# Three weight matrices of an encoder layer kept in HBM with gaps between their row groups

## The chip, the cores and the metric

The kernel runs on all 8 cores of one Trainium2 chip, as one program on each core with its own copy of every input. Each core computes 32 of the 256 tokens, and no core talks to another. The metric is the time on the device of the slowest core, in microseconds; the median of 3 runs of the kernel before is 779.9 us (779.02 to 779.91).

## The reference

One layer of an encoder in float32, with 256 tokens of width 2048. Neighbourhood attention and gated linear attention are left out here but for the products around them:

```python
h = layer_norm(x, ln_emb_g, ln_emb_b)
z = h @ w_in + b_in
...
y_a = neighbourhood_attention(na_q, na_k, na_v, na_rpb) @ w_proj_a
y_b = gated_linear_attention(...) @ w_proj_b
merged = sigmoid(gate_a) * y_a + sigmoid(gate_b) * y_b
h = layer_norm(2 ** 0.25 * h + merged @ w_out, ln_a_g, ln_a_b)
ple = (p @ w_ple) * sigmoid(h @ w_ple_gate)
q = h @ peer_wq
# 8 heads: the top 16 of 128 keys in each of two halves, then the top 16 of their 256 pairs
expert, gate = top_pairs(q, peer_sub_keys)
y_c = sum_e gate_e * gelu(h . peer_u[expert_e]) * peer_v[expert_e]
h = layer_norm(2 ** 0.25 * h + y_c + ple, ln_b_g, ln_b_b)
```

w_out, peer_wq and w_ple_gate are 2048 x 2048 each, 16.78 MB in float32. peer_u and peer_v have 16,384 rows of 2048.

## The kernel before, in words

Every core reads all weights from its HBM and multiplies them with its own tokens. The weights come as a stream of tiles. A tile is 128 partitions x 2048 float32 in SBUF (1024 KB). For w_out, peer_wq and w_ple_gate tile k is rows 128 k to 128 k + 127 of the matrix, one contiguous stretch of HBM, and each matrix has 16 such tiles. The tiles of w_in were put together on the host, so that they too are contiguous.

`_stream` (called once, as `STREAM`) lays down one order of all tiles: first the tiles of w_in with w_proj_b among the last of them, then `LATE` = w_proj_a, w_out, peer_wq, w_ple_gate, w_ple. SyncE (SP) issues this order from the block at the head of the program: for each position it waits until the slot is free (`tile_used`), asks `source` for the destination and the source, and issues one DMA (L397). The slots are a ring of `RING` = 9 tiles, so up to nine tiles are under way or waiting to be used.

```python
if pos >= RING:
    sp.wait_ge(tile_used, pos - RING + 1)
dst, src = source(m, k)
sp.dma_start(dst, src).then_inc(landed[pos % RING], 16)
```

TensorE (PE) goes through the same order. `arrive` waits until a tile has landed, `light` multiplies it with the core's 32 tokens, in four matmuls of 512 columns (the profile counts twice as many records), and counts `tile_used` up. All matmuls stand under the helper's line L452. Around the matrices of the change:

- ahead of w_out stands the merging of the two attentions, behind its last tile the first of the two layer norms (VectorE and ScalarE), which gives the rows that peer_wq and w_ple_gate are multiplied with;
- the product with peer_wq is turned behind w_ple_gate's tile 0 (`pq_turned`), and the key scores come behind its tile 1 (`key_scores`). From them VectorE takes the top-k (L1260 to L1300);
- GpSimd (POOL) then gathers rows of peer_u (L425) and later of peer_v (L443) with indirect DMAs, 128 rows of 8 KB each, 32 of each table. The buffers are ring slots that are free again and some tiles that are used no more. The first gathers run beside the last tiles of w_ple_gate and w_ple; VectorE multiplies the rows of peer_u with the token (L1422), PE sums those of peer_v;
- the last layer norm and the store follow.

On the host, `_shared` makes the arrays that all cores are given, among them w_out, peer_wq and w_ple_gate as they are; `kernel` turns them into the program's inputs, with the shapes that `_shared` gave them.

Of the kernel before, what the change touches and what calls it, by code (L numbers as in the profile page):

```python
# [24 lines left out]
P = 128  # L25
D = 2048
T = 256
OWN = T // CORES
KC = D // P
# [66 lines left out]
AT = {tile: n for n, tile in enumerate(STREAM)}  # L96
# [62 lines left out]
def encoder_layer(nc, x_in, consts, vectors, folded, na_bias, w_in, w_rank, decay_up,  # L159
# [4 lines left out]
    with ExitStack() as ctx:  # L164
# [64 lines left out]
        rows = xn[:, D:2 * D]  # L229
# [53 lines left out]
        def slot(pos, a=0, b=TILE, p0=0, p1=P):  # L283
            s = pos % RING * TILE
            return ring[p0:p1, s + a:s + b]
# [81 lines left out]
        @block.sync  # L367
        def _(sp):
            def source(m, k):

                whole = {"pa": w_proj_a, "pb": w_proj_b, "wo": w_out, "wq": peer_wq, "pg": w_ple_gate, "ple": w_ple}
                if m in whole:
                    return slot(AT[m, k]), whole[m][k * P:(k + 1) * P, :]
                if m in IN_AT:
                    return slot(AT[m, k]), w_in[IN_AT[m] + k]
                if m == "rank":
                    return slot(AT[m, k], 0, KC * 64), w_rank

                return slot(AT[m, k], 0, GLA_K, 32 * k, 32 * (k + 1)), decay_up[k]

            for tt in range(BLOCKS):
                for half in range(2):
                    a = tt * D + half * (D // 2)
                    sp.dma_start(xn[:, a:a + D // 2],
                                 x_in[2 * tt + half]).then_inc(x_landed[2 * tt + half], 16)
            sp.dma_start(const[:, 0:K_SAME], consts[:, 0:K_SAME]).then_inc(ident_landed, 16)
            sp.dma_start(vec[:], vectors).then_inc(ident_landed, 16)
            for r in range(4):
                sp.dma_start(fold[32 * r:32 * r + FOLD, :], folded[r]).then_inc(fold_landed, 16)
            for pos, (m, k) in enumerate(STREAM):  # L390
                if (m, k) == ("up", 0):
                    sp.dma_start(const[:, K_SAME:K_COLS], consts[:, K_SAME:K_COLS]).then_inc(tables_landed, 16)
# [6 lines that stand above are left out]
            sp.wait_ge(out_ready, 1)  # L399
            sp.dma_start(out, tmp[:]).then_inc(out_stored, 16)  # L400
            sp.wait_ge(out_stored, 16)
# [1083 lines left out]
    return c  # L1485


def _shared(a):

    import numpy as np  # L1490

    w, b = a["w_in"][0], a["b_in"][0]
    w_rank = np.zeros((D, 64), w.dtype)
    up = np.zeros((2, 32, GLA_K), w.dtype)
    vectors = np.zeros((P, V_COLS), b.dtype)
    for d, x in enumerate(("f", "b")):
        at = C_LR + d * RANK
        w_rank[:, 32 * d:32 * d + RANK] = w[:, at:at + RANK]
        vectors[32 * d:32 * d + RANK, V_RANK] = b[at:at + RANK]

        vectors[32 * d + RANK, V_RANK] = 1.0
        up[d, :RANK] = a["gla_gk_up_" + x][0]
        up[d, RANK] = a["gla_gk_bias_" + x][0]
    vectors[:, V_GAIN:V_GAIN + KC] = a["ln_emb_g"].reshape(KC, P).T
    vectors[:, V_SHIFT:V_SHIFT + KC] = a["ln_emb_b"].reshape(KC, P).T
    vectors[:, V_GK:V_GK + KB] = b[C_GK:C_GK + GLA_K].reshape(KB, P).T
    vectors[:, V_NK:V_NK + KB] = b[C_NK:C_NK + NA_W].reshape(KB, P).T
    vectors[:, V_NV:V_NV + KB] = b[C_NV:C_NV + NA_W].reshape(KB, P).T
    q = np.concatenate([b[C_GQ:C_GQ + GLA_K].reshape(FOLD, -1), b[C_NQ:C_NQ + NA_W].reshape(FOLD, -1)], axis=1)
    tables = {"a_g": a["ln_a_g"], "a_b": a["ln_a_b"],  # L1510
              "b_g": a["ln_b_g"], "b_b": a["ln_b_b"], "norm": np.tile(a["gla_norm_g"].reshape(-1), FOLD),
              "gg": b[C_GG:C_GG + D], "ga": b[C_GA:C_GA + D], "gb": b[C_GB:C_GB + D], "gv": b[C_GV:C_GV + D], "q": q}
    folded = np.zeros((4, FOLD, 3 * FW), b.dtype)
    for n, name in enumerate(FOLDED):
        folded[n % 4, :, n // 4 * FW:(n // 4 + 1) * FW] = tables[name].reshape(FOLD, FW)
    tiles = []
    for m, at in IN_COLS.items():
        rows = D // TILES_OF[m] // P
        cols = D // rows
        tiles.append(w[:, at:at + cols].reshape(TILES_OF[m], rows, P, cols).transpose(0, 2, 1, 3).reshape(-1, P, D))  # L1520
    return {"vectors": vectors, "folded": folded, "w_in": np.concatenate(tiles),
            "w_rank": w_rank.reshape(KC, P, 64).transpose(1, 0, 2).reshape(P, KC * 64), "decay_up": up,
            "w_proj_a": a["w_proj_a"][0], "w_proj_b": a["w_proj_b"][0], "w_out": a["w_out"][0], "w_ple": a["w_ple"][0],
            "peer_wq": a["peer_wq"][0], "w_ple_gate": a["w_ple_gate"][0],
            "keys": a["peer_sub_keys"][0].reshape(HP, NKEYS, P).transpose(2, 0, 1).reshape(P, HP * NKEYS),
            "peer_u": a["peer_u"][0], "peer_v": a["peer_v"][0]}

# [39 lines left out]
```

## Time and profile before

| | |
|---|---|
| median of 3 runs | 779.9 us |
| the profiled execution, time on the device | 778.95 us |
| its span (slowest core, core 3) | 777.0 us |
| spans of the 8 cores | 771.6 to 777.0 us |
| bytes moved by DMA on core 3 | 256.17 MB |
| DMA issues for each of w_out, peer_wq and w_ple_gate | 16 of 1024.0 KB |

The page gives one execution on the slowest core, cut into 40 slices of 19.4 us. "DMA" is the mean busy share of the core's 16 DMA engines in tenths, "GB/s" what they moved. A window is a stretch of the span; for each engine it gives the busy time and the number of instructions, then the clock granted to PE as a share of full speed, the busy share of the DMA engines, and their rate. The chain is the work that ended last, followed back from the end. Times from issue to landing hold the wait in the queue behind earlier tiles.

### The profile page before, as it was taken

To read this page: it belongs to the slowest core of one execution; us is meant where nothing else is said; L and a number is where in the kernel's file an instruction comes from. 1 tells how busy PE (TensorE), PEld (TensorE's weight loads), DVE (VectorE), ACT (ScalarE), POOL (GpSimd) and SP (SyncE) were. 2 spreads that over 40 slices of the span, in tenths; PEclk is the share of its full clock that TensorE was granted. 3 is DMA by queue.
4 is the path that set the end of the run, shared out by engine and by line. 5 is a ranking of instruction groups with operands and counts; after the bars stand their busy time and mean duration, and the time that the engine had idled before them with its cause. 6 is when DMAs were issued, how large, how long until landed. Compare 5 with 4: busy or idle time off the path is not lost.

```text
span 777.0 us, 7069 instructions; the slowest of 8 cores (771.6 to 777.0 us)
## 1 busy us (share of the span) xinstructions
PE 529.0 (68%) x3083; PEld 236.4 (30%) x3083; DVE 172.6 (22%) x332; ACT 67.7 (9%) x119; POOL 103.8 (13%) x71
## 2 busy tenths in 40 slices
PE   2899999786997788777755656866555160087665
PEld 2436564453685422222100001101023060071000
DVE  4112000003120010000000001004848998710001
ACT  2144111000020020010000000101020000010000
POOL 0000000000000000000000000000061578936300
PEclk9969999988998999889555665656576555557555
DMA  8999999999999999999999999999999999999971
GB/s 259 338 346 340 333 348 342 340 334 342 345 343 342 331 341 344 348 333 340 345 341 338 337 337 346 345 336 337 342 343 334 324 338 345 347 332 333 342 293 62
DMA packets 36558, 256.17 MB, mean 330 GB/s; under 512 B 4695, under 2 KB 4823, under 8 KB 5879
## 3 DMA queue, kind: packets, MB, share of 16 engines
q1 hardware_dynamic: 27056, 190.93, 72.2%
q0 software_dynamic: 9472, 64.80, 24.2%
q8 instruction: 24, 0.39, 0.2%
q14 instruction: 6, 0.05, 0.0%
HBM read 259.18 MB, written 0.26 MB: 334 GB/s over the span
## 4 chain that ended last, share of the span: by engine, by line
DMA 57%; PE 26%; DVE 10%; ACT 3%; POOL 2%; issue 2%; SPq 0%; DVEq 0%; POOLq 0%; ACTq 0%
PE psum L452 25%; DMA weight_ring<-w_in 22%; DMA x_normed<-peer_v,expert_index_once 8%; DMA weight_ring<-w_out 7%; DMA weight_ring<-peer_u,expert_index 6%; DMA weight_ring<-w_ple_gate 3%; DMA weight_ring<-w_proj_a 3%; DMA weight_ring<-peer_wq 3%; DMA weight_ring<-w_proj_b 3%; DVE weight_ring L1422 2%; POOL weight_ring L425 2%; DMA vector_table<-vectors 1%; DVE decay_logs L1092 1%; PE psum L468 1%; DVE decay_logs L1097 1%
## 5 line engine op out<-in xcount | busy, mean ns | idle before, releaser
L452 PE MATMUL psum<-weight_ring,h_features 128*32 128x256 f32 (+2 forms) x832 | 117.0, 548 | 18.2 <-DMA weight_ring<-w_in 18.2
L452 PE MATMUL psum<-h_features,weight_ring 128*128 128x160 f32 (+2 forms) x544 | 110.2, 365 | 15.1 <-DMA weight_ring<-w_in 15.1
L452 PE MATMUL psum<-weight_ring,transposed_a 128*32 128x512 f32 x384 | 79.3, 922 | 47.8 <-DMA weight_ring<-w_ple_gate 22.4
L452 PEld LDWEIGHTS psum<-h_features,weight_ring 128*128 128x128 f32 (+1 forms) x544 | 95.5, 203 | 36.8 <-DMA weight_ring<-w_in 20.4
L452 PE MATMUL psum<-decay_logs,decays 128*128 128x32 f32 (+2 forms) x160 | 30.1, 378 | 63.8 <-DVE decay_logs L1414 47.0
L452 PEld LDWEIGHTS psum<-weight_ring,h_features 128*32 128x32 f32 (+1 forms) x832 | 32.6, 125 | 89.0 <-issue 56.4
L1422 DVE SCALAR_TENSOR_TENSOR weight_ring<-weight_ring,x_normed 128x2048 f32<-128x2048 f32 x24 | 54.6, 2291 | 11.3 <-DMA weight_ring<-peer_u,expert_index 11.2
L452 PEld LDWEIGHTS psum<-decay_logs,decays 128*128 128x128 f32 (+1 forms) x160 | 29.7, 288 | 67.2 <-issue 48.8
L425 POOL DMA_INDIRECT x_normed<-peer_u,expert_index x4 | 6.6, 1640 | 322.5 <-DVE expert_index L1300 321.7
L425 POOL DMA_INDIRECT weight_ring<-peer_u,expert_index x24 | 42.8, 1783 | 32.0 <-DVE weight_ring L1422 26.1
L452 PE MATMUL psum<-weight_ring,expert_weight_sel 128*32 128x512 f32 x168 | 35.1, 943 | 17.1 <-DMA weight_ring<-peer_v,expert_index_once 16.0
L452 PE MATMUL psum<-weight_ring,transposed_b 128*32 128x512 f32 x128 | 27.9, 974 | 19.7 <-DMA weight_ring<-w_out 19.0
L452 PEld LDWEIGHTS psum<-weight_ring,transposed_a 128*32 128x32 f32 x384 | 9.9, 132 | 102.3 <-DMA weight_ring<-w_ple_gate 36.8
L443 POOL DMA_INDIRECT weight_ring<-peer_v,expert_index_once x21 | 26.9, 1282 | 24.9 <-PE psum L452 20.9
L412 POOL DMA_DIRECT2D x_normed<-keys x1 | 0.5, 538 | 174.5 <-PE psum L452 174.5
L452 PE MATMUL psum<-weight_ring,na_out_t 128*32 128x512 f32 x64 | 14.6, 1001 | 10.7 <-DMA weight_ring<-w_proj_a 10.7
L1115 DVE TENSOR_SCALAR keys_by_feature<-psum,vector_table 128x256 f32<-128x256 f32 (+1 forms) x8 | 2.9, 428 | 79.5 <-PE psum L452 79.5
L452 PE MATMUL psum<-constants,decay_logs 128*128 128x288 f32 (+1 forms) x96 | 19.9, 349 | 0.9 <-DVE decay_logs L1097 0.9
L452 PE MATMUL psum<-weight_ring,decays 128*32 128x512 f32 x128 | 16.3, 598 | 6.1 <-DMA weight_ring<-w_in 6.1
L452 PEld LDWEIGHTS psum<-weight_ring,expert_weight_sel 128*32 128x32 f32 x168 | 4.5, 133 | 45.0 <-DMA weight_ring<-peer_v,expert_index_once 39.3
L1437 DVE SCALAR_TENSOR_TENSOR folded_sum<-residual,psum 128x512 f32<-128x512 f32 x1 | 0.7, 689 | 74.5 <-PE psum L452 74.5
L452 PEld LDWEIGHTS psum<-weight_ring,transposed_b 128*32 128x32 f32 x128 | 3.3, 138 | 43.0 <-DMA weight_ring<-w_out 40.6
(224 smaller groups left out, 370.0 us busy)
## 6 DMA issues: line engine op xcount, KB each, us to landing
weight_ring<-w_in SPq DMA_DIRECT2D x104, 1024.0 KB, 22.2
weight_ring<-w_proj_b SPq DMA_DIRECT2D x16, 1024.0 KB, 25.4
weight_ring<-w_out SPq DMA_DIRECT2D x16, 1024.0 KB, 26.5
weight_ring<-peer_wq SPq DMA_DIRECT2D x16, 1024.0 KB, 25.8
weight_ring<-w_ple_gate SPq DMA_DIRECT2D x16, 1024.0 KB, 26.2
weight_ring<-w_proj_a SPq DMA_DIRECT2D x8, 1024.0 KB, 26.6
x_normed<-x_in SPq DMA_DIRECT2D x4, 512.0 KB, 7.8
weight_ring<-w_ple SPq DMA_DIRECT2D x2, 1024.0 KB, 40.2
```

The costliest lines, as they stand in the source:

```text
L412: pool.dma_start(key_t, keys).then_inc(keys_landed, 16)
L425: pool.indirect_dma_start(out=rows_slot(n), out_offset=None, in_=peer_u, in_offset=bass.IndirectOffsetOnAxis(ap=experts[:, g:g + 1], axis= ...
L443: pool.indirect_dma_start(out=rows_slot(n), out_offset=None, in_=peer_v, in_offset=bass.IndirectOffsetOnAxis(ap=experts_v[:, g:g + 1], axi ...
L452: return pe.matmul(dst, lhs, rhs, start=start, stop=stop, skip_group_check=True)
L468: ins = pe.transpose(bank(c // 2, c % 2 * T + tt * P, c % 2 * T + (tt + 1) * P), xn[:, a:a + P], ident)
L1092: dve.tensor_scalar(logs[:, d * half:(d + 1) * half], ps[:, 0:half], 0.0, None, ALU.min).then_inc(z_min, 1)
L1097: dve.tensor_tensor(v, v, logs_abs[:, d * half:(d + 1) * half], ALU.subtract).then_inc(logs_ready, 1)
L1115: ins = dve.tensor_scalar(dst[:, fb * step:fb * step + tokens], bank(fb // 2, o, o + tokens), column(at + fb), None, ALU.add)
L1422: dve.scalar_tensor_tensor(out=rows_slot(g), in0=rows_slot(g), scalar=1.0, in1=rows, op0=ALU.mult, op1=ALU.mult, accum_out=hidden[:, g:g + ...
L1437: ins = dve.scalar_tensor_tensor(out=cur[:], in0=rest[:], scalar=1.0, in1=bank(LIGHT_BANK["y"]), op0=ALU.mult, op1=ALU.add, accum_out=smal ...
```

## The change

w_out and peer_wq are given as 16 tiles of 16 groups, a group being 8 rows (64 KB) in one piece and a gap behind it: 128 floats (512 bytes) for w_out, 1152 floats (4608 bytes) for peer_wq. w_ple_gate is given as 16 tiles of 128 rows with 128 floats (512 bytes) behind each row. `source` reads them without the gaps, for w_out and peer_wq as a source of three dimensions (16 groups, 8 rows, 2048), for w_ple_gate as rows at a distance of 8704 bytes. The destination is the same slot as before. The gaps hold zeros; they are laid on the host.

```diff
             def source(m, k):
 
-                whole = {"pa": w_proj_a, "pb": w_proj_b, "wo": w_out, "wq": peer_wq, "pg": w_ple_gate, "ple": w_ple}
+                whole = {"pa": w_proj_a, "pb": w_proj_b, "ple": w_ple}
+                apart = {"wo": w_out, "wq": peer_wq, "pg": w_ple_gate}
+                if m in apart:
+                    rows = apart[m][k][:, 0:D * (apart[m].shape[2] // D)]
+                    return slot(AT[m, k]), rows.rearrange("i (j n) -> i j n", n=D) if apart[m].shape[1] < P else rows
                 if m in whole:
                     return slot(AT[m, k]), whole[m][k * P:(k + 1) * P, :]
...
+def _apart(w, rows, gap):
+
+    import numpy as np
+
+    w = w.reshape(KC, P // rows, rows * D)
+    return np.concatenate([w, np.zeros((KC, P // rows, gap), w.dtype)], axis=2)
...
-            "w_proj_a": a["w_proj_a"][0], "w_proj_b": a["w_proj_b"][0], "w_out": a["w_out"][0], "w_ple": a["w_ple"][0],
-            "peer_wq": a["peer_wq"][0], "w_ple_gate": a["w_ple_gate"][0],
+            "w_proj_a": a["w_proj_a"][0], "w_proj_b": a["w_proj_b"][0], "w_out": _apart(a["w_out"][0], 8, P), "w_ple": a["w_ple"][0],
+            "peer_wq": _apart(a["peer_wq"][0], 8, D // 2 + P),
+            "w_ple_gate": _apart(a["w_ple_gate"][0], 1, P),
```

KC is 16, P is 128, D is 2048.

## Rows read from the trace of the kernel before

**Rows 1.** The page: span, DMA share and rate in 40 slices, the queue of SP.
```profile
span 777.0 us, 7069 instructions; the slowest of 8 cores (771.6 to 777.0 us)
...
DMA  8999999999999999999999999999999999999971
GB/s 259 338 346 340 333 348 342 340 334 342 345 343 342 331 341 344 348 333 340 345 341 338 337 337 346 345 336 337 342 343 334 324 338 345 347 332 333 342 293 62
...
q1 hardware_dynamic: 27056, 190.93, 72.2%
```

**Rows 2.** The page: the chain that ended last, by engine and by line.
```profile
DMA 57%; PE 26%; DVE 10%; ACT 3%; POOL 2%; issue 2%; SPq 0%; DVEq 0%; POOLq 0%; ACTq 0%
PE psum L452 25%; DMA weight_ring<-w_in 22%; DMA x_normed<-peer_v,expert_index_once 8%; DMA weight_ring<-w_out 7%; DMA weight_ring<-peer_u,expert_index 6%; DMA weight_ring<-w_ple_gate 3%; DMA weight_ring<-w_proj_a 3%; DMA weight_ring<-peer_wq 3%; DMA weight_ring<-w_proj_b 3%; DVE weight_ring L1422 2%; POOL weight_ring L425 2%; DMA vector_table<-vectors 1%; DVE decay_logs L1092 1%; PE psum L468 1%; DVE decay_logs L1097 1%
```

**Rows 3.** The page: DMA issues, KB of each, median us from issue to landing.
```profile
weight_ring<-w_out SPq DMA_DIRECT2D x16, 1024.0 KB, 26.5
weight_ring<-peer_wq SPq DMA_DIRECT2D x16, 1024.0 KB, 25.8
weight_ring<-w_ple_gate SPq DMA_DIRECT2D x16, 1024.0 KB, 26.2
```

**Rows 4.** Windows of core 3: engines' busy us, PE clock, DMA share, GB/s.
```profile
424.00:473.00 49.00, 27.64 (x132) 3.88 (x131) 1.38 (x2) 0.60 (x1) 0.00 (x0) 0.60 1.00 340
473.00:524.00 51.00, 36.42 (x148) 7.21 (x152) 2.51 (x6) 4.06 (x8) 0.00 (x0) 0.57 1.00 341
524.00:565.00 41.00, 23.59 (x140) 4.00 (x132) 27.18 (x75) 3.30 (x5) 1.00 (x1) 0.62 1.00 339
565.00:640.00 75.00, 36.51 (x247) 25.41 (x247) 60.39 (x126) 7.68 (x13) 40.49 (x25) 0.61 0.99 336
640.00:690.00 50.00, 8.85 (x42) 8.88 (x42) 32.64 (x31) 2.01 (x3) 41.52 (x20) 0.50 0.99 344
690.00:740.00 50.00, 35.58 (x188) 9.78 (x191) 1.01 (x1) 0.73 (x2) 18.77 (x19) 0.60 0.99 335
740.00:770.00 30.00, 20.98 (x96) 2.12 (x88) 0.00 (x0) 0.00 (x0) 0.00 (x0) 0.56 0.52 200
```

**Rows 5.** Windows of cores 0 and 5: w_proj_a (397 to 422 us), w_out.
```profile
core 0: us, PE busy (x) PEld busy (x) DVE busy (x) ACT busy (x) POOL busy (x), PEclk, DMA share, GB/s
...
397.00:422.00 25.00, 14.69 (x72) 1.59 (x64) 0.69 (x1) 0.00 (x0) 0.00 (x0) 0.57 0.99 344
424.00:473.00 49.00, 29.41 (x132) 4.01 (x132) 0.58 (x2) 0.60 (x1) 0.00 (x0) 0.57 1.00 339
...
core 5: us, PE busy (x) PEld busy (x) DVE busy (x) ACT busy (x) POOL busy (x), PEclk, DMA share, GB/s
...
397.00:422.00 25.00, 15.48 (x64) 1.64 (x64) 1.17 (x3) 0.00 (x0) 0.00 (x0) 0.50 0.99 347
```

**Rows 6.** Timeline of PE on core 3: a tile each of peer_wq, w_ple_gate.
```profile
517.34 1.93 PE L452 MATMUL psum<-weight_ring,transposed_a 128*32 128x512 f32 x8 [1.43 <-DMA weight_ring<-peer_wq]
...
526.63 1.93 PE L452 MATMUL psum<-weight_ring,transposed_a 128*32 128x512 f32 x8 [1.09 <-DMA weight_ring<-w_ple_gate]
```

**Rows 7.** Line L397, SP's issues: min/median/max ns of one issue.
```profile
L397 SPq DMA_DIRECT2D weight_ring<-w_in x104: 327/328/1027, 6.0 to 332.9; - x104
...
L397 SPq DMA_DIRECT2D weight_ring<-w_out x16: 327/328/328, 399.3 to 446.5; - x16
```

**Rows 8.** Waits of SP's queue: us in total, times, longest.
```profile
SPq L397 <- PE psum L452: 481.6, 171, 12.4
```

**Rows 9.** The chain in order of time: start us, us, what.
```profile
502.84 27.10 DMA weight_ring<-w_ple_gate
...
565.46 0.97 POOL h_features L425
...
736.16 32.45 DMA x_normed<-peer_v,expert_index_once
768.65 1.84 PE psum L452 x8
```

## The prediction

> **What bounds the kernel now.** I read the page first. Its profiled execution took 778.95 us on the device, of which 777.0 us are the span of the slowest core, so about 2 us lie outside the span. The median of the runs shown is 779.9 us, 0.95 us above this execution. I sum against the 778.95 us and add the sum to the median. In [rows 1] the reader is to see that the 16 DMA engines are at 0.9 busy or more in all slices but the first and the last two, and that they move 324 to 348 GB/s there, whatever the program does beside it. The share of the chain by engine and line [rows 2] says the same: DMA holds 57% of it, and weight tiles of several matrices stand in it, w_out with 7%, w_ple_gate and peer_wq with 3% each.
>
> Then the windows of core 3 [rows 4]. While w_out, peer_wq and w_ple_gate arrive, the DMA share is 1.00 and the rate 340, 341 and 339 GB/s. In the gathers that follow (565 to 740 us) the share is 0.99 and the rate 336, 344 and 335. Only behind 740 us does the share fall. ScalarE is under a tenth busy in the first three of these windows, and VectorE (DVE) too in the first two; its 27 us in the third are the top-k of the experts. TensorE (PE) is busy for 56% and 71% of the first two. It multiplies a tile of these matrices in 1.93 us and then waits 1.1 to 1.4 us for the next [rows 6]; a tile is 1,048,576 bytes, which at 340 GB/s is 3.08 us. So a tile's arrival is the last wait of this stage, with 1.1 us to spare on PE.
>
> **The change part by part.** The number of tiles, their bytes, their places in the ring and the order of issue stay: 16 tiles of 1024 KB of each of the three matrices [rows 3]. The gaps are not read. What moves is where a row lies in HBM.
>
> The transfer itself. 48 tiles are 3 x 16.78 MB. At the rates of [rows 4] they take 16.78/340 = 49.3 us, 16.78/341 = 49.2 us and 16.78/339 = 49.5 us, together 148.0 us. That is all the time the change can touch directly. 0.2% of the kernel's time, about what a measurement can tell from no change, is 1.56 us, and so 1.05% of these 148.0 us: the mean rate of the 50.33 MB has to reach 343.7 GB/s, or fall to 336.5, before anything can be seen.
>
> No row of this kernel shows a weight tile with gaps, so I bound the price by other rows. Upper rate: the same DMA engines reach 348 GB/s in their best full slices [rows 1], and the contiguous tiles of w_proj_a run at 344 GB/s on core 0 and 347 on core 5 [rows 5]. At 348 the 50.33 MB take 144.6 us, 3.4 us less. Lower rate: the worst full slice among contiguous tiles has 331 GB/s and the worst one among gathers has 324 [rows 1]. At 331 they take 152.1 us, 4.1 us more; at 324, 155.3 us, 7.3 us more.
>
> Which value is nearest? For w_out and peer_wq a row is still followed by its neighbour, in runs of 64 KB, which is nearest to the contiguous tile: 340 and 341 GB/s, no change. For w_ple_gate every row of 8 KB stands alone. The nearest rows are the gathers, which fetch rows of 8 KB from unrelated places of a table: weighted over 565 to 740 us they run at (75 x 336 + 50 x 344 + 50 x 335)/175 = 338 GB/s. Against 339 that is 0.1 us for 16.78 MB, and I take nothing. The strongest point is this comparison: contiguous tiles and rows from anywhere have the same rate within about 1% while the engines are never idle. So the rate looks like a limit that does not ask how the rows lie. The contiguous form alone scatters by more: 339 GB/s for w_out on core 0 against 344 for w_proj_a just before it, and 347 for w_proj_a on core 5, one form in all three [rows 5]. A difference between matrices in one such window is therefore no sign of a good or a bad layout.
>
> The Trainium skill has a rule on the other side, in "DMA: Bandwidth & Descriptors", section "Latency and other measured facts": rows at a pitch of a large power of two (512 KiB to 8 MiB) slow a copy, and 4 KiB more of pitch restore its rate while 192 bytes do not; it calls the cause an inference. Its pitches are far larger than any here, and no run here shows a padded tile. By the trace the sum is 0; by that rule it would be the gain of the first rival below. The Trainium skill's page "HBM Reference", section "Specifications (TRN2)", gives about 358 GB/s for a core when both of a pair stream; at that rate the 50.33 MB would take 140.6 us, 7.4 us less, an estimate by that page alone.
>
> Issue on SyncE's queue (SP). One issue takes 328 ns now, for w_out as for every contiguous tile, with 1,027 ns as the longest of w_in [rows 7]. Should the gapped source cost up to that longest one, SP still needs 1.03 us for a tile that takes 3.08 us. It spends 481.6 us waiting for free slots [rows 8], and issues 25.8 to 26.5 us ahead of the landing [rows 3]. Price nothing on either side; without that cover, 0.7 us x 48 = 34 us at most. If the source were cut into more or smaller pieces, the price would be in the DMA time; I include that in the slower rival below.
>
> Does a saving, or a loss, reach the end? The ends of peer_wq and of the first w_ple_gate tiles lead to the key scores, the top-k on DVE, and the first gather on GpSimd (POOL) at 565.46 us [rows 9]. The rest of w_ple_gate lies beside that top-k; but it is queue work that the gathers must get past, and the DMA share stays at 0.99 to 740 us [rows 4]. With no idle DMA time in between, a microsecond taken from the weights is a microsecond earlier at the last gather. That lands 32.45 us after its issue, and leaves 8 us of PE, ScalarE and DVE behind it, unchanged [rows 9]. I count the factor as 1. Nothing else is late next: PE has 1.1 us of slack a tile, and at 348 GB/s a tile still takes 3.01 us.
>
> Sum: 0 (w_out) + 0 (peer_wq) + 0 (w_ple_gate) + 0 (issue) = 0, that is 778.95 us for an execution like the profiled one and 779.9 us for the median.
>
> **The rivals.** *Faster: the engines run in step.* 16 DMA engines share a tile of 128 rows, 8 rows or 64 KB each. If they start at distances that are multiples of 64 KB and so meet in the same part of HBM, a shift of 512, 4608 or 4096 bytes from one share to the next spreads them out. (4096 is what eight rows with 512 bytes each add up to.) For it: the best slices show that the same engines can do 348 GB/s, and they are busy all the time while doing 340, so there is something they wait for. Against it: the gathered rows, which have no common pitch, gain nothing over contiguous tiles. Time: 779.9 - 3.4 = 776.5 us if all three reach 348; 779.9 - 2.3 = 777.6 us if 512 bytes do nothing and two of the three gain. (The Trainium skill's rule on pitches, named above from "DMA: Bandwidth & Descriptors", is of this kind, and would single out the shifts of 4608 and 4096.)
>
> *Slower: a gapped source is dearer to read.* Rows then no longer begin at multiples of 8 KB, and the source has three dimensions for w_out and peer_wq; either could give another division over the engines, or pieces that HBM serves less well. Place: the landing of these 48 tiles. It decides once the rate falls under 336.5 GB/s. For it: the gathers, which are also separate rows, have stretches of 335 and 336 GB/s. Against it: the same bytes in rows of 8 KB, and gathers at 344 between 640 and 690 us. Time: 784.0 us at 331 GB/s, 782.1 us at 335.
>
> *No effect because it does not do what it says:* no row tells which engine reads which rows; if an engine's share is not one group of 64 KB, the shift does not separate the engines. The time is then 779.9 us, as in the forecast, and I count it there.
>
> **How the numbers follow.** Forecast, limit indifferent to layout: 0.43. Faster rival: 0.35, since the best slices are 2% above these windows and 1.05% is enough, though the gathers speak against it. Slower rival: 0.22, since its stretches of 335 and 336 GB/s stand in the gathers alone. The forecast alone spans 778.3 to 781.5 us. The range goes from 775.5 us (348 GB/s, and 1 us for the spread of the runs, 779.02 to 779.91) to 784.0 us (331 GB/s); the 324 GB/s end and rates above 348 are left out, with under 2 in 10 between them.
>
> **What would show it.** Right: the windows of the three matrices at 337 to 344 GB/s with a share of 1.00; the 27,056 packets and 190.93 MB of q1 [rows 1] again; landing after about 26 us; the first gather within 1.5 us of 565.5 us. The faster rival would show these windows at 345 or more, with w_in and the gathers as before, and the first gather 2 us or more earlier. If only peer_wq and w_ple_gate gained, the shift of 512 bytes would be too small. The slower rival would show rates under 336, more packets, or landings over 27 us. The forecast is wrong if the three windows move together by over 1%, or if a stage without changed data moves.

## The result and the profile after

The changed kernel takes 824.6 us, the median of 4 runs (821.73 to 827.97), against 779.9 us for the kernel before, now of 4 runs as well (779.02 to 781.32). The ratio is 1.0579, with a 95% interval of 1.0547 to 1.0612: slower by 5.8%, far outside the predicted range of 775.5 to 784.0 us. A ratio leaves out executions in which the cores of one die ran behind those of the other at a lower granted clock, or that took over 1.5% longer than the fastest, so it need not be the quotient of the medians beside it. The profiled execution took 827.97 us with a span of 826.0 us, 49.0 us more than before.

The page of the kernel after; its rows answer to [rows 1]. The slices are 20.65 us here:

```profile
span 826.0 us, 7069 instructions; the slowest of 8 cores (784.7 to 826.0 us)
...
DMA  9999999999999999999999999999999999999982
GB/s 275 343 338 346 339 338 338 338 338 347 340 332 346 344 341 334 342 335 344 344 226 228 229 229 228 229 229 287 328 346 346 337 322 348 344 340 324 340 323 85
...
q1 hardware_dynamic: 27056, 190.93, 74.5%
...
weight_ring<-w_out SPq DMA_DIRECT2D x16, 1024.0 KB, 39.4
weight_ring<-peer_wq SPq DMA_DIRECT2D x16, 1024.0 KB, 39.2
weight_ring<-w_ple_gate SPq DMA_DIRECT2D x16, 1024.0 KB, 29.8
```

The reader is to see a hole of seven slices at 226 to 229 GB/s, in which the DMA engines are as busy as ever, with the same number of packets and bytes as before. The landings of w_out and peer_wq went from 26.5 and 25.8 us [rows 3] to over 39.

Windows of core 3, as in [rows 4] (w_proj_a, w_out, peer_wq, the last of w_ple_gate):

```profile
380.00:410.00 30.00, 19.23 (x80) 2.04 (x80) 0.69 (x1) 0.00 (x0) 0.00 (x0) 0.50 0.99 344
435.00:495.00 60.00, 25.47 (x108) 2.61 (x104) 0.00 (x0) 0.00 (x0) 0.00 (x0) 0.50 1.02 228
505.00:565.00 60.00, 35.91 (x124) 5.67 (x124) 0.41 (x1) 2.99 (x5) 0.00 (x0) 0.50 1.02 228
585.00:612.00 27.00, 15.12 (x64) 1.60 (x64) 23.41 (x57) 0.23 (x1) 1.00 (x1) 0.50 0.99 339
```

The two matrices in groups run at 228 GB/s instead of 340 and 341; w_ple_gate, whose rows have gaps too, has the 339 it had. At 228 GB/s the 33.55 MB of w_out and peer_wq take 147.2 us, against 98.5 us in the prediction's sum: 48.7 us more, which is nearly all of the 49.0 us between the spans. From share and rate the mean time of a packet of 8192 bytes can be worked out: 16 engines x share x 8192 / rate, which gives 16 x 1.00 x 8192 / 340 = 385 ns before and 16 x 1.02 x 8192 / 228 = 586 ns here. The trace's record of single packets shows that the two means are made up differently. In the window of w_out before, half of the packets took at most 309 ns and one in a hundred over 925; in that of w_out now, 98 of 100 took between 516 and 628 ns. Before, some packets wait; now nearly every packet is slow.

The chain shows the loss carried to the first gather (565.46 us before [rows 9]), which is 46.6 us later:

```profile
612.09 0.97 POOL h_features L429
```

SP's issues, now on line L401 (min/median/max ns of one), beside 327/328/328 for w_out before [rows 7]:

```profile
L401 SPq DMA_DIRECT2D weight_ring<-w_out x16: 536/536/662, 398.0 to 459.6; - x16
L401 SPq DMA_DIRECT2D weight_ring<-peer_wq x16: 536/536/537, 464.2 to 533.1; - x16
L401 SPq DMA_DIRECT2D weight_ring<-w_ple_gate x16: 327/328/341, 537.7 to 594.8; - x16
```

Only the issues with a source of three dimensions take longer. And the cores no longer agree. Here are the spans of four of them, and windows of cores 0 and 1 from the same stretch:

```profile
core 0: 815.4 us, clock 0.724
core 1: 784.7 us, clock 0.746
core 2: 813.6 us, clock 0.720
core 3: 826.0 us, clock 0.711
```

```profile
core 0: us, PE busy (x) PEld busy (x) DVE busy (x) ACT busy (x) POOL busy (x), PEclk, DMA share, GB/s
505.00:540.00 35.00, 23.09 (x76) 3.52 (x72) 0.00 (x0) 2.39 (x4) 0.00 (x0) 0.50 1.01 233
...
core 1: us, PE busy (x) PEld busy (x) DVE busy (x) ACT busy (x) POOL busy (x), PEclk, DMA share, GB/s
505.00:540.00 35.00, 19.51 (x90) 2.92 (x86) 0.00 (x0) 1.79 (x3) 0.00 (x0) 0.69 1.02 324
```

Core 1 runs the same program at 324 GB/s while core 0 has 233. Between 440 and 500 us, while all of them load tiles in groups, the eight cores have 231, 302, 237, 228, 323, 290, 234 and 266 GB/s. So the loss is not a fixed price of a packet: it differs from core to core, with values in between, and the slowest core sets the time.

### The profile page after: what moved, and what is told of

Read it like the earlier page. It is cut to its first block, busy times and chain, and to the rows that moved or that the text cites. A ratio compares the mean times of both kernels' runs of the same rounds, so it can differ in the third digit from the quotient of the medians.

```text
span 826.0 us, 7069 instructions; the slowest of 8 cores (784.7 to 826.0 us)
## 1 busy us (share of the span) xinstructions
PE 537.7 (65%) x3083; PEld 238.1 (29%) x3083; DVE 173.0 (21%) x332; ACT 67.9 (8%) x119; POOL 91.2 (11%) x71
## 4 chain that ended last, share of the span: by engine, by line
DMA 63%; PE 21%; DVE 9%; ACT 3%; issue 2%; POOL 2%; DVEq 0%; SPq 0%; POOLq 0%; ACTq 0%
DMA weight_ring<-w_in 23%; PE psum L456 20%; DMA weight_ring<-w_out 10%; DMA weight_ring<-peer_u,expert_index 8%; DMA x_normed<-peer_v,expert_index_once 7%; DMA weight_ring<-peer_wq 5%; DMA weight_ring<-w_ple_gate 4%; DMA weight_ring<-w_proj_a 3%; DMA weight_ring<-w_proj_b 3%; DVE weight_ring L1426 2%; POOL weight_ring L429 1%; DMA x_normed<-x_in 1%; DVE decay_logs L1101 1%; DVE decays L1383 1%; PE psum L472 1%
## 5 line engine op out<-in xcount | busy, mean ns | idle before, releaser
L456 PE MATMUL psum<-weight_ring,transposed_a 128*32 128x512 f32 x384 | 81.9, 946 | 64.9 <-DMA weight_ring<-peer_wq 28.3
L456 PE MATMUL psum<-h_features,weight_ring 128*128 128x160 f32 (+2 forms) x544 | 113.1, 372 | 16.3 <-DMA weight_ring<-w_in 16.3
L456 PEld LDWEIGHTS psum<-h_features,weight_ring 128*128 128x128 f32 (+1 forms) x544 | 98.2, 208 | 38.9 <-DMA weight_ring<-w_in 22.4
L456 PE MATMUL psum<-weight_ring,transposed_b 128*32 128x512 f32 x128 | 30.9, 1061 | 39.7 <-DMA weight_ring<-w_out 39.0
L429 POOL DMA_INDIRECT x_normed<-peer_u,expert_index x4 | 4.8, 1202 | 368.7 <-DVE expert_index L1304 367.9
L429 POOL DMA_INDIRECT weight_ring<-peer_u,expert_index x24 | 33.2, 1382 | 45.7 <-DVE weight_ring L1426 37.5
L1264 DVE MAX8 h_features<-h_features 128x8 f32<-128x128 f32 (+1 forms) x6 | 2.0, 339 | 75.0 <-ACT h_features L915 74.5
```

What stands on the lines that cost most here:

```text
L429: pool.indirect_dma_start(out=rows_slot(n), out_offset=None, in_=peer_u, in_offset=bass.IndirectOffsetOnAxis(ap=experts[:, g:g + 1], axis= ...
L456: return pe.matmul(dst, lhs, rhs, start=start, stop=stop, skip_group_check=True)
L1264: top.step(dve.max(values[:, 0:8], x))
```

## The experiments

Two questions: is it the gaps or the form of the source, and what does that form do?

**Gaps alone.** All three matrices with 512 bytes behind every row, read with two dimensions:

```diff
-            "w_proj_a": a["w_proj_a"][0], "w_proj_b": a["w_proj_b"][0], "w_out": _apart(a["w_out"][0], 8, P), "w_ple": a["w_ple"][0],
-            "peer_wq": _apart(a["peer_wq"][0], 8, D // 2 + P),
+            "w_proj_a": a["w_proj_a"][0], "w_proj_b": a["w_proj_b"][0], "w_out": _apart(a["w_out"][0], 1, P), "w_ple": a["w_ple"][0],
+            "peer_wq": _apart(a["peer_wq"][0], 1, P),
```

> All three matrices have a gap of 512 bytes behind every row, so w_out and peer_wq are read with two dimensions again (128 rows at a distance of 8704 bytes). Theory A, the three-dimensional source divides a tile over the DMA engines in another way and that halves their pace: the windows of all three run at 338 to 344 GB/s, an issue takes 328 ns again, and the time is 778 to 782 us. Theory B, the gaps themselves make HBM slower: w_out and peer_wq stay well under 300 GB/s and the time is 800 us or more.

Measured: ratio 0.9994 (0.9976 to 1.0011). Core 0, its slowest, in the windows of w_out, peer_wq and w_ple_gate:

```profile
424.00:473.00 49.00, 29.47 (x136) 4.00 (x132) 1.38 (x2) 0.60 (x1) 0.00 (x0) 0.57 0.99 339
475.00:523.00 48.00, 34.92 (x144) 6.78 (x144) 2.51 (x6) 4.06 (x8) 0.00 (x0) 0.57 1.00 342
526.00:565.00 39.00, 22.32 (x132) 4.19 (x132) 25.47 (x75) 3.30 (x5) 1.00 (x1) 0.59 1.00 338
```

An issue took 328 ns again. Its time of 783.26 us is a little over the expected 782, beside 782.7 us of the kernel before in the same series. Gaps of 512 bytes behind each row neither cost nor gain.

**The parts of the change.** Only the groups (w_ple_gate as before), and only w_ple_gate's gaps:

```diff
-            "w_ple_gate": _apart(a["w_ple_gate"][0], 1, P),
+            "w_ple_gate": a["w_ple_gate"][0],
...
```

This is the first of the two; `source` then reads w_ple_gate as in the kernel before. The second does the same with w_out and peer_wq and keeps w_ple_gate's gaps.

> w_out and peer_wq in gapped groups of 64 KB as in the change, w_ple_gate contiguous as before. Theory A: the whole loss is here, 822 to 828 us, with 228 to 240 GB/s on core 3 or on whichever core is slowest, and 536 ns an issue. Theory B, if the rows of w_ple_gate cost something as well: 5 us or more less than the change, under 819 us.

> Only w_ple_gate has its gaps, w_out and peer_wq as before. Theory A: 778 to 782 us, no difference that can be measured. Theory B, gaps cost: over 782 us. Gaps that gain, as the rival of the prediction had it: under 778.3 us, with the window of w_ple_gate at 345 GB/s or more.

Measured: groups only 1.0568 (1.0531 to 1.0604), 829.39 us, with 228 GB/s on core 7 and 536 ns an issue; the gate only 1.0006 (0.9985 to 1.0027), 783.13 us beside 782.7. The first time is 1.4 us over the expected range. The second stands by the letter in theory B's range (over 782 us), but the kernel before, at 782.7 us in the same series, stands there too, and the interval of the ratio holds 1. The whole loss lies in the groups.

**The form without gaps.** The source keeps three dimensions, with quite other addresses:

```diff
+def _interleaved(w):
+    return w.reshape(KC, 16, 8, D).transpose(0, 2, 1, 3)
...
+                if m in apart:
+                    return slot(AT[m, k]), apart[m][k].rearrange("j i n -> i j n")
```

> No gaps at all. The host lays row 8 g + j of a tile of w_out and peer_wq at row 16 j + g, and the source is 16 groups of 8 rows with a distance of 8 KB between groups and 128 KB between rows. The source has three dimensions as in the change, but the addresses are others: where the change gives each group 64 KB in one piece, here the 16 groups lie row by row beside each other. Theory A (the form of the source decides): 815 to 835 us, with core rates of 228 to 240 GB/s in these windows as in the change. Theory B (distances of 64 KB and a gap decide): 778 to 785 us, with 335 GB/s or more.

Measured: 822.18 us (821.51 to 830.39, 4 runs) beside 782.7, 5.0% more. Core 6, its slowest:

```profile
440.00:500.00 60.00, 25.65 (x108) 2.62 (x104) 0.18 (x1) 0.00 (x0) 0.00 (x0) 0.50 1.01 231
510.00:560.00 50.00, 29.29 (x96) 4.21 (x96) 0.00 (x0) 2.39 (x4) 0.00 (x0) 0.50 1.01 228
```

No gap, no distance of 64 KB, the same rate: theory A holds, and the form decides, not where the rows lie.

**How many engines, and what they share.** The outer count of a side is the number of steps of its first dimension: 16 groups for the source of the change, 128 partitions for the destination. Here w_out alone comes in 2, 4 and 8 groups, with peer_wq and w_ple_gate as in the kernel before:

```diff
-            "w_proj_a": a["w_proj_a"][0], "w_proj_b": a["w_proj_b"][0], "w_out": _apart(a["w_out"][0], 8, P), "w_ple": a["w_ple"][0],
+            "w_proj_a": a["w_proj_a"][0], "w_proj_b": a["w_proj_b"][0], "w_out": _apart(a["w_out"][0], 64, P), "w_ple": a["w_ple"][0],
...
```

(and 32, and 16 in place of 64).

> w_out alone is gapped, as 2 groups of 64 rows (512 KB) with 512 bytes behind each; everything else as before. If the outer dimension of the source sets how many DMA engines a transfer uses, two engines carry w_out, and the DMA share falls towards 2/16 = 0.13. Theory P (an engine takes consecutive partitions, engines that write the same eighth of SBUF's ports share its pace; 8192 bytes in 309 ns are 26.5 GB/s for an engine by itself): the two engines write different ports, 2 x 26.5 = 53 GB/s, 16.78 MB in 316 us, the kernel about 1047 us. Theory Q (every packet of this form is slower by itself, about 575 ns): 28.5 GB/s, 589 us, the kernel about 1320 us. Theory R (HBM serves these addresses badly when 16 engines ask at once): 53 GB/s like P.

> w_out alone, as 4 groups of 32 rows (256 KB) with 512 bytes behind each. Four engines carry it. Theory P: engines 0 and 1 walk through the same ports in the same order, and so do 2 and 3; each pair in step has the pace of one, 53 GB/s again with packets of about 618 ns, the kernel about 1047 us, no faster than with two groups. Theory Q: 57 GB/s, 294 us for w_out, the kernel about 1025 us. Theory R: four engines cannot load HBM, 106 GB/s with packets of 309 ns, 158 us, the kernel about 890 us.

> w_out alone, as 8 groups of 16 rows (128 KB) with 512 bytes behind each. Eight engines carry it. Theory P: pairs of engines share ports, 106 GB/s with packets of about 618 ns, the kernel about 890 us. Theory Q: 114 GB/s, the kernel about 878 us. Theory R: 212 GB/s with packets of 309 ns, the kernel about 810 us.

Measured: 1052.79, 896.19 and 821.84 us, one run each, beside 780.71 us of the kernel before. A window of w_out in each of the three, in this order:

```profile
450.00:700.00 250.00, 25.14 (x104) 2.61 (x104) 0.00 (x0) 0.00 (x0) 0.00 (x0) 0.50 0.13 53
```

```profile
440.00:540.00 100.00, 19.68 (x84) 2.02 (x80) 0.00 (x0) 0.00 (x0) 0.00 (x0) 0.50 0.25 106
```

```profile
440.00:470.00 30.00, 11.61 (x48) 1.21 (x48) 0.00 (x0) 0.00 (x0) 0.00 (x0) 0.50 0.50 212
```

The share is 2/16, 4/16 and 8/16: the outer count of the source does set the number of engines, and these engines are never idle. 53, 106 and 212 GB/s are 26.5 GB/s for each engine, and a packet takes 16 x 0.50 x 8192 / 212 = 309 ns in the last. So a packet of this form is not slow by itself, and theory Q falls. But theory P's "in step" failed as well, for four and for eight groups: in these windows no pair of engines held each other up. These rates are theory R's. The times are 6 to 12 us over theory R's, and the traces show a stretch that no theory named, in which the last tiles of w_out run beside the first, contiguous ones of peer_wq. With eight groups:

```profile
480.00:510.00 30.00, 5.80 (x24) 0.60 (x24) 0.00 (x0) 0.00 (x0) 0.00 (x0) 0.50 1.01 222
```

All 16 engines are busy there, a packet takes 16 x 1.01 x 8192 / 222 = 596 ns, and PE gets a tile of w_out every 9.5 us instead of every 4.9 us. So a transfer in groups and a contiguous one hold each other up too.

**The destination alone.** No gaps, two dimensions, contiguous rows; a tile of w_out and peer_wq comes as two transfers of 64 partitions:

```diff
+                if m in ("wo", "wq"):
+                    for p in range(0, P, P // 2):
+                        sp.dma_start(dst[p:p + P // 2, :], src[p:p + P // 2, :]).then_inc(landed[pos % RING], 16)
+                    continue
...
```

`arrive` waits for both transfers of such a tile.

> No gaps and two dimensions: every tile of w_out and peer_wq comes as two transfers of 64 contiguous rows into partitions 0 to 63 and 64 to 127. Theory P: a transfer to 64 partitions reaches half of the ports, so the 16 engines share 8 ports whatever the source looks like; 215 to 240 GB/s where they stay in step, the kernel 810 to 830 us, and less where the two halves get out of step on a core. Theories Q and R (the form or the addresses of the source decide): 335 to 344 GB/s, the kernel 778 to 785 us.

Measured: ratio 1.0458 (1.0351 to 1.0566), from runs of 811.00 and 823.06 us; all four runs go from 811.00 to 830.86. Core 7 of the profiled execution (824.72 us), in which the eight cores have 231 to 309 GB/s in the first of these windows:

```profile
440.00:500.00 60.00, 25.80 (x107) 3.19 (x107) 0.88 (x4) 0.81 (x2) 0.00 (x0) 0.50 1.02 231
510.00:540.00 30.00, 19.60 (x60) 3.20 (x56) 0.00 (x0) 1.79 (x3) 0.00 (x0) 0.50 1.02 231
```

The same hole, with the rows in one piece as in the kernel before. Theory R, which blames the addresses, falls here as the general cause, and so does every explanation that needs three dimensions.

**Two controls.** The same number of issues, but cut by columns (the edit is shown against the halves by rows); and three dimensions on both sides, with 128 as the outer count:

```diff
-                    for p in range(0, P, P // 2):
-                        sp.dma_start(dst[p:p + P // 2, :], src[p:p + P // 2, :]).then_inc(landed[pos % RING], 16)
+                    for c in range(0, D, D // 2):
+                        sp.dma_start(dst[:, c:c + D // 2], src[:, c:c + D // 2]).then_inc(landed[pos % RING], 16)
```

> Every tile of w_out and peer_wq comes as two transfers again, with two dimensions and no gaps, but cut by columns: each goes to all 128 partitions, 4 KB of every row. Theory P (which partitions an engine writes decides): 330 GB/s or more, the kernel 778 to 786 us, although there are as many issues as with the two halves by rows. Rival N (twice the issues are what slowed the halves by rows): 240 GB/s or less, the kernel 810 us or more.

```diff
+                    return slot(AT[m, k]).rearrange("p (h n) -> p h n", h=2), apart[m][k][:, :, 0:D // 2]
...
```

> w_out and peer_wq are given as 128 rows of 2 x 4 KB with 512 bytes behind each 4 KB, so that source and destination both have three dimensions that cannot be merged, but the outer one is 128 on both sides. Theory P1 (a source with another outer count than the destination makes an engine take 8 consecutive partitions): 330 GB/s or more, the kernel 778 to 786 us. Theory P2 (any transfer of three dimensions makes an engine take 8 consecutive partitions): 230 to 260 GB/s on the slowest core, with every packet of 4 KB at about twice its time alone, the kernel 810 to 835 us. If an issue takes about 536 ns and the rate is 330 or more, the longer issue costs nothing by itself.

Measured: by columns 1.0081 (1.0058 to 1.0103), 787.76 us; 128 rows of two halves 1.0037 (1.0018 to 1.0055), 785.18 us. Their windows of w_out and peer_wq:

```profile
424.00:473.00 49.00, 28.16 (x120) 3.52 (x116) 1.38 (x2) 0.60 (x1) 0.00 (x0) 0.50 1.00 315
475.00:523.00 48.00, 34.42 (x132) 6.71 (x136) 2.51 (x6) 4.06 (x8) 0.00 (x0) 0.54 1.00 330
```

```profile
424.00:473.00 49.00, 30.15 (x132) 3.84 (x124) 1.38 (x2) 0.60 (x1) 0.00 (x0) 0.53 1.01 334
475.00:523.00 48.00, 31.21 (x136) 6.08 (x128) 2.51 (x6) 4.07 (x8) 0.00 (x0) 0.64 1.01 330
```

Both are without the hole, though a little below 340. The first is under the expected 330 in one window, and 2 us over the expected time. Both intervals lie above 1, so the small loss is there. Both runs move pieces of 4 KB; whether these cost it, or the issues, was not separated. The issue of the second kernel was expected at about 536 ns and took a median of 2,857 ns for w_out and 3,092 for peer_wq; with the engines' share at 1.01 they were not left idle by it. Neither many issues nor three dimensions bring the hole; outer counts that differ (16 against 128) do, and so does a destination of 64 partitions.

**The sharing by itself.** Transfers behind the last store of the kernel before, with HBM nearly idle, to chosen partitions; the source is w_in each time:

```diff
+            def load(n, first, last, step):
+                for half in range(2):
+                    rows = w_in[RING * half:RING * (half + 1), first:last:step, :].rearrange("s p n -> p s n")
+                    ring_rows = ring[first:last:step, :].rearrange("p (s n) -> p s n", n=TILE)
+                    sp.dma_start(ring_rows, rows).then_inc(port_load[n], 16)
+                    sp.wait_ge(port_load[n], 16 * (half + 1))
...
```

> The kernel before, and behind its last store ten more transfers, one at a time, that read rows of w_in into ring slots that are no more used: twice nine rows of 8 KB to each of a set of partitions, 4 or 16 of them, so that 4 or 16 engines move nine packets each per transfer and HBM is far from loaded. The sets in order: partitions 0 to 3; 0, 4, 8, 12; 0, 32, 64, 96; 0 to 15; 0, 8, ... 120. Theory P (an engine takes its outer row, and engines that write the same group of partitions share the pace of one, groups being 4 partitions and their neighbours 32 further): packets of about 1240 ns in the first set (four engines on one), 310 in the second, 620 in the third (two on each of two), 1240 in the fourth (four on each of four), 620 in the fifth (two on each of eight). By the pages of the Trainium skill these groups are the 16 ports of "SBUF — State Buffer". Rival (HBM or the engines' number sets the pace, and the partitions do not matter): the first three sets alike with about 310 ns, and the fourth and fifth alike.

One run. The second transfer of each set on core 5, from its issue to the next issue (the last one to the end):

```profile
789.40:801.96 12.56, 0.00 (x0) 0.00 (x0) 0.00 (x0) 0.00 (x0) 0.00 (x0) 0.50 0.19 23
...
807.89:812.96 5.07, 0.00 (x0) 0.00 (x0) 0.00 (x0) 0.00 (x0) 0.00 (x0) 0.50 0.16 58
...
820.61:828.20 7.59, 0.00 (x0) 0.00 (x0) 0.00 (x0) 0.00 (x0) 0.00 (x0) 0.50 0.17 39
...
841.73:854.46 12.73, 0.00 (x0) 0.00 (x0) 0.00 (x0) 0.00 (x0) 0.00 (x0) 0.50 0.77 93
...
862.44:870.67 8.23, 0.00 (x0) 0.00 (x0) 0.00 (x0) 0.00 (x0) 0.00 (x0) 0.50 0.65 143
```

Engines' time (16 x share x length) over the number of packets (36, 36, 36, 144, 144) gives a mean packet of 1,061, 361, 573, 1,089 and 594 ns. Expected were 1240, 310, 620, 1240 and 620. The means also hold the first and last packets of a transfer; in the trace's record of single packets the medians of these five transfers are 1,227, 309, 640, 1,236 and 656 ns, and those of the other seven cores are within 7% of them. Three transfers of as many bytes on four engines differ by 3 to 1 in the mean packet. Packets to partitions 0 to 3 share the pace of one engine, those to 0, 4, 8 and 12 do not, and those to 0 and 32 do (likewise 64 and 96). The rival falls: neither the load on HBM nor the number of engines sets this pace.

One thing changes along with the partitions: `first:last:step` stands on both sides, so the sets also read other rows of w_in. Two runs above speak for the partitions. If an engine takes one group, the interleaved source has 16 neighbouring rows read at once, like the fourth set, and its packets take 16 x 1.01 x 8192 / 231 = 573 ns and not 1,089. Four groups begin 256 KB and 512 bytes apart, close to the 256 KB between the rows of the third set, and their packets take 309 ns and not 573. A run with the same rows sent to other partitions was not made.

These groups are the ports that the Trainium skill lists in "SBUF — State Buffer", section "Door 1: The DMA port swizzle": 4 partitions and the 4 that lie 32 further on. The run agrees for the partitions tried, with packets of 1,061 ns for four engines on one such group, 573 for two on each of two, and 361 for one on each of four.

## Why the prediction was wrong

**The bound and the way to the end: right.** The stage was bound by the landing of tiles. The 48.7 us worked out from the rates arrive as 46.6 us at the first gather and 49.0 us at the end of the span, so the factor of 1 held, to within 2.4 us.

**w_ple_gate: right.** Nothing, by the gate alone (1.0006) and by its window of 339 GB/s.

**Issue: right in its cover.** The longer issue that I bounded by 1,027 ns came, with 536 ns, and cost nothing that shows: at 228 GB/s a tile takes 4.6 us, and its issue 0.54.

**w_out and peer_wq: the step that failed.** "In runs of 64 KB, which is nearest to the contiguous tile: 340 and 341 GB/s, no change." I chose the nearest row by how rows lie in HBM, and put this term at 0. It measured 48.7 us. The runs show that where the rows lie made no difference (gaps alone: 0.9994; other addresses with the same form: the same 228 to 231 GB/s). What the change altered is the form of the transfer, 16 groups against 128 partitions; by the runs with 2, 4 and 8 groups this form sets how a transfer is divided over the engines, and so, as far as the runs can tell, which engines write the same port of SBUF. All rows that I took for bounds, 324 to 348 GB/s, come from transfers whose engines are not known to share a port. They bounded the noise of one mechanism and said nothing of the other.

**The slower rival had the mechanism in half a sentence** ("another division over the engines") and the price from the wrong rows: 784.0 us at 331 GB/s. Its signs came (228 GB/s, landings of 39 us), but not its size. A pair of engines that shares one pace has a price of its own, up to twice the packet time. The transfers of 4 or 16 partitions show that factor, and the tiles of the change came to 586 ns where an engine alone takes 309.

**The faster rival: wrong.** Gaps of 512 bytes behind each row gave 0.9994 (0.9976 to 1.0011) on all three matrices. The other distances were tried only together with the groups, so the gaps of 4608 bytes alone were not measured.

**How the mechanism goes, as far as it is shown.** Shown: a source with outer count 16, 8, 4 or 2 against 128 uses that many engines. Shown, but for the rows that changed along with them: engines that write one group of partitions share one engine's pace. Not seen, since no row tells which engine writes where: that with 16 groups an engine takes 8 consecutive partitions, two ports, so that engines 0 and 4, 1 and 5 and so on walk over the same two ports. It fits the rates of the change and of the halves, of which 64 partitions would give 4 to an engine, with engines 0 and 8 on one port; it was not what four and eight groups were expected to show. By the Trainium skill's page "DMA: Bandwidth & Descriptors", section "The descriptor swizzle", a plain transfer to 128 partitions gives each engine a port of its own. The trace of the interleaved run agrees: contiguous tiles of w_ple_gate reach 421 GB/s on core 5, shown in the last section, which is 16 x 1.01 x 8192 / 421 = 314 ns a packet, about an engine's pace by itself.

**What stays open.** Why four and eight groups ran by themselves without any sharing while 16 mostly shared; why all engines slowed down when their last tiles ran beside contiguous ones (222 GB/s), which no theory above covers; and why the cores differ (core 1 at 324 GB/s beside core 0 at 233). An engine that walks over four or eight ports can be out of step with its partner for good, while one with two ports can avoid it only at exactly half a round; that is an argument and was not tried.

## What to carry to other kernels

Judge a change of layout first by what it does to the shape of the transfer, and only then by where the bytes lie: the outer counts on both sides decide how many DMA engines work and, as far as these runs tell, which part of SBUF each of them writes. Keep 128 partitions as the outer count of source and destination; a gap behind each row keeps that, a gap behind each group of rows does not. In a profile, engines that are all busy at a lower rate with the same packets point to something shared, and the packet time worked out from share and rate, set beside that of an engine alone, tells by how much.

## What the runs showed of the hardware that was not expected

On the slowest core, a contiguous tile that comes as two transfers of 64 partitions runs at 231 GB/s instead of 340, while two transfers of 128 partitions and half the columns run at 315 and 330. One engine by itself moves 26.5 GB/s whether two, four or eight of them work; and four engines on one group of partitions are as slow as about one, 1,061 ns a packet instead of 361. The same program on cores of one chip was slow on some and nearly undisturbed on others (784.7 to 826.0 us), where the kernel before had 771.6 to 777.0.

So 340 GB/s is less than 16 engines can do (16 x 26.5 = 424). The interleaved run shows it: there core 5 has already come to w_ple_gate, in contiguous tiles, while core 4 is still in the slow part:

```profile
core 5: us, PE busy (x) PEld busy (x) DVE busy (x) ACT busy (x) POOL busy (x), PEclk, DMA share, GB/s
535.00:550.00 15.00, 9.73 (x88) 2.78 (x84) 7.14 (x35) 2.48 (x3) 0.00 (x0) 0.84 1.01 421
...
core 4: us, PE busy (x) PEld busy (x) DVE busy (x) ACT busy (x) POOL busy (x), PEclk, DMA share, GB/s
535.00:550.00 15.00, 8.64 (x30) 1.30 (x34) 0.00 (x0) 0.60 (x1) 0.00 (x0) 0.50 1.01 254
```

In the kernel before, these two cores have 339 and 338 GB/s in the window of w_out. What holds a core at 340 therefore lies outside its own engines, and 348 GB/s, the prediction's upper rate, was no limit of theirs. Which other core or part it shares that limit with was not tried.
